# An encoder layer with 32 experts: three weight pairs kept outside the ring move from experts 3, 5 and 7 to experts 1, 2 and 3, and one written-out group of experts becomes part of the loop

**Trace summary.** How to read it: one execution, slowest core, us unless ns; L and a number is a source line. 1 busy time by engine, 2 the same in 40 slices (tenths; PEclk the granted TensorE clock), 3 DMA queues, 4 the chain that set the end, 5 groups by cost and what they waited for, 6 DMA issues and landing times.

```text
span 1221.9 us, 14630 instructions
## 1 busy us (share of the span) xinstructions
PE 1178.9 (96%) x5577; PEld 563.3 (46%) x5577; DVE 360.9 (30%) x1013; ACT 194.1 (16%) x402; POOL 21.1 (2%) x36
## 2 busy tenths in 40 slices
PE   9999999999999999999999999999999999999996
PEld 7888888887433333333333333333333333333332
DVE  4515897122322222322222223222222222222212
ACT  2222444001111111111111111111111111111112
POOL 0001011000000000000000000000000000000000
PEclk9999999999999999999999999999999999999999
DMA  9945443667899999999999999999999999999994
GB/s 305 330 138 173 156 151 133 262 255 291 325 427 427 427 428 428 428 427 428 428 428 429 428 429 429 427 429 429 429 429 428 428 429 429 429 428 428 428 427 192
DMA packets 71191, 448.98 MB, mean 367 GB/s; under 512 B 6504, under 2 KB 44012, under 8 KB 45805
## 3 DMA queue, kind: packets, MB, share of 16 engines
q1 hardware_dynamic: 67898, 446.85, 89.1%
q10 hardware_dynamic: 3251, 1.54, 0.5%
HBM read 447.29 MB, written 1.08 MB: 367 GB/s over the span
## 4 chain that ended last, share of the span: by engine, by line
PE 76%; DMA 20%; ACT 2%; DVE 1%; issue 1%; ACTq 0%; POOL 0%; SPq 0%; DVEq 0%
PE bank L842 41%; DMA ring<-in_w_mlp_dram 19%; PE bank L562 14%; PE bank L565 4%; PE bank L837 4%; PE bank L817 4%; PE bank L881 1%; PE bank L826 1%; ACT arena L1238 1%; PE bank L831 1%; PE bank L685 1%; PE bank L675 1%; PE bank L751 1%; PE bank L538 1%; PE bank L646 1%
## 5 line engine op out<-in xcount | busy, mean ns | idle before, releaser
L842 PE MATMUL bank<-ring,arena 128*64 128x512 f32 x2992 | 668.4, 595 | 22.4 <-DMA ring<-in_w_mlp_dram 19.9
L842 PEld LDWEIGHTS bank<-ring,arena 128*64 128x64 f32 x2992 | 206.4, 137 | 428.2 <-issue 380.5
L1660 DVE TENSOR_TENSOR arena<-bank,b1T 128x256 f32<-128x256 f32 x126 | 53.1, 421 | 485.8 <-PE bank L881 482.8
L562 PE MATMUL bank<-hT,ring 128*128 128x256 f32 x544 | 119.6, 379 | 0.0
L562 PEld LDWEIGHTS bank<-hT,ring 128*128 128x128 f32 x544 | 103.1, 190 | 14.3 <-issue 0.4
L1235 ACT ACTIVATE arena<-bank 128x512 f32<-128x512 f32 x32 | 19.1, 597 | 410.8 <-PE bank L842 410.8
L1646 DVE TENSOR_TENSOR arena<-bank,prmT 128x512 f32<-128x512 f32 x31 | 21.4, 691 | 181.6 <-PE bank L826 181.6
L837 PE MATMUL bank<-arena 64*128 64x512 f32 x256 | 63.6, 615 | 1.7 <-ACT arena L1283 0.9
L817 PE MATMUL bank<-xres,arena 128*64 128x512 f32 x248 | 60.0, 605 | 0.0
L565 PE MATMUL bank<-ring,hT 128*128 128x256 f32 x256 | 56.7, 379 | 0.0
L565 PEld LDWEIGHTS bank<-ring,hT 128*128 128x128 f32 x256 | 48.2, 190 | 6.3
(11 more groups left out here) (246 smaller groups left out, 704.5 us busy)
## 6 DMA issues: line engine op xcount, KB each, us to landing
ring<-in_w_mlp_dram SPq DMA_DIRECT2D x186, 2048.0 KB, 28.6
ring<-in_w_in_dram SPq DMA_DIRECT2D x24, 1024.0 KB, 11.8
ring<-in_w_mlp_dram SPq DMA_DIRECT2D x6, 1024.0 KB, 32.8
ring<-in_w_br_attn_dram SPq DMA_DIRECT2D x4, 1024.0 KB, 5.1
ring<-in_w_br_ssm_dram SPq DMA_DIRECT2D x4, 1024.0 KB, 5.1
ring<-in_w_out_dram SPq DMA_DIRECT2D x4, 1024.0 KB, 5.0
arena<-in_w_mlp_dram SPq DMA_DIRECT2D x3, 1024.0 KB, 13.1
arena<-acs_rows SPq DMA_DIRECT2D x4, 512.0 KB, 6.2
```

The costliest lines, as they stand in the source:

```text
L562: last = nc.tensor.matmul(o, w[:, k, a * P:(a + 1) * P], rhs[:, k, :], start=(k == 0), stop=(k == KD - 1))
L842: return nc.tensor.matmul(bank[b][side * CAP:(side + 1) * CAP, :], tokens, w, start=start, stop=stop, skip_group_check=True)
L1660: step(V.tensor_tensor(o, side(bank[up + b][:, :]), bias_h.to_broadcast([P, 4, CAP]), ALU.add))
```

**Old kernel.**

| | us |
|---|---|
| median of three runs | 1224.08 (1223.88 to 1226.63) |
| the profiled execution, its own time | 1223.8 |
| its span, first to last instruction | 1221.9 |
| PE busy | 1178.9 (96%) |
| VectorE busy | 360.9 (30%) |
| ScalarE busy | 194.1 (16%) |
| data moved | 448.98 MB, a mean of 367 GB/s over the span |

**Task.**

```python
def token_mixer(h, w_in, ...):
    ...
    return (g_s * br_ssm + g_a * br_attn) @ w_out

def moe_ffn(h, w_router, b_router, w_mlp1, b_mlp1, w_mlp2, b_mlp2):
    logits = (hf @ w_router + b_router).astype(jnp.float32)
    top_val, top_idx = lax.top_k(logits, TOP_K)
    top_w = jax.nn.softmax(top_val, axis=-1).astype(h.dtype)
    ...
        hm = xblk @ w_mlp1[e] + b_mlp1[e]
        gate, up = hm[:, :D_EXPERT], hm[:, D_EXPERT:]
        gate = jnp.minimum(gate, SWIGLU_LIMIT)
        up = jnp.clip(up, -SWIGLU_LIMIT, SWIGLU_LIMIT)
        act = gate * jax.nn.sigmoid(SWIGLU_ALPHA * gate) * (up + 1)
        return act @ w_mlp2[e] + b_mlp2[e]
    ...

x = x + token_mixer(rmsnorm(x, g_mix[l]), ...)
x = x + moe_ffn(rmsnorm(x, g_ffn[l]), ...)
return rmsnorm(x, g_final)
```

**Change tried.**

`UNROLLED` goes from 2 to 1, so on PE one group of four experts is written out at the start, and the loop runs from group 1 (six rounds in place of five). `AWAY_PAIRS` goes from (20, 32, 44), the third pairs of experts 3, 5 and 7, to (10, 16, 22), the fifth pairs of experts 1, 2 and 3. The list of ring pairs on SP covers two groups in place of three, and its loop starts a group earlier. The halves outside the ring lie where they lay and are loaded at the same points of the program; they are other rows of the weights.

```diff
-UNROLLED = 2
+UNROLLED = 1
 BODY = 4
 LAST_HALF = (1, 2)
-AWAY_PAIRS = (20, 32, 44)
+AWAY_PAIRS = (10, 16, 22)
 RING_PAIRS = tuple(g for g in range((UNROLLED + 1) * BODY * EXP_PAIRS) if g not in AWAY_PAIRS)
...
-        AWAY = {40: mix_only[:, :], 41: hN_row, 64: arena[:, 3856:5904], 65: arena[:, 5904:7952],
-                88: arena[:, 7952:10000], 89: hT_row}
-        AWAY_EARLY = (40, 41, 64, 65, 88)
+        AWAY = {20: mix_only[:, :], 21: hN_row, 32: arena[:, 3856:5904], 33: arena[:, 5904:7952],
+                44: arena[:, 7952:10000], 45: hT_row}
+        AWAY_EARLY = (20, 21, 32, 33, 44)
...
-            load_away(89)
+            load_away(45)
```

**Outcome.** New time over old: 1.0053, so slower.

The changed kernel takes 1230.72 us in the median of four runs (1229.09 to 1231.46), before 1223.98 in the same comparison. The ratio is 1.0053 with a 95% interval of 1.0041 to 1.0065, so 5.0 to 8.0 us slower. The forecast was 1230.5, in a range of 1227.5 to 1233.5. The profiled execution took 1230.5 us, 1.8 around its span of 1228.7.

What follows compares the result with a forecast made beforehand. The loads were taken to bound the kernel, though PE holds most of the chain. The profiled 1223.8 us plus 6.5 of empty DMA time, with code and loop at nothing, gave 1230.3, or 1230.5 for the median; range 1227.5 to 1233.5.

Steps and rivals of the forecast that it cites:

- The bound: Whole kernel: the loads set the end; a microsecond of empty DMA engines after 330 us is a microsecond at the end.
- the eleventh load: Eleventh load behind the one issued at 351.2 us: lands at 426.8 and not 420.3, 6.5 us late.
- Rival 1: Last third of the kernel: PE, not the loads, sets the end; no change, 1223.8 to 1225 us; 4%.
- The three pairs: Experts 1, 2 and 3: each issues five loads, not six, wins 2.2 us and loses 4.9; 6.5 us in all.
- the landing rule: Weight loads: each lands 4.9 us after the landing before or 7.8 us after its own issue, whichever is later.
- The single steps: Loads issued at 364.7, 391.8 and 419.0 us: engines empty for 1.2, 2.6 and 2.7 us before they land.
- The place r = 4: Fifth pair of an expert: use falls behind the ring's longest pause, 13.5 us from the issue at r = 3 to r = 5.
- Program code: Code transfers sharing the DMA engines: some four fall away; taken as 0, bounds 1.2 us less and 1.2 more.
- The loop: PE's loop, now entered at 419 us and not 528, one more round: taken as nothing, bounds zero to 7.8 us.
- Rival 3: PE's loop entry at 419 us: PE stands still with just one load in flight; up to 1237 us; 7%.
- What PE would wait for: PE's first waits for a load: near 670 and not 750 us, some three experts earlier.

Runs made afterwards that it cites:

- All early: Against the kernel before: pairs 10, 16 and 22 outside the ring, two groups still written out; 1231.08 us, 6.8 over before.
- one early: Against the kernel before: pairs 10, 32 and 44 outside the ring, two groups written out; 1227.98 us, 3.7 over before.
- two early: Against the kernel before: pairs 10, 16 and 44 outside the ring, two groups written out; 1231.08 us, 6.8 over before.
- Three in a row: Against the kernel before: pairs 44, 45 and 46, all in expert 7, outside the ring, two groups written out; 1224.59 us, 0.3 over before.
- Third pairs: Against the changed kernel: pairs 8, 14 and 20 outside the ring, not 10, 16 and 22; one group written out; 1230.19 us, 6.4 over before.
- five groups: Against the kernel before: five groups written out on PE, not two, pairs 20, 32 and 44 kept; 1228.33 us, 4.5 over before.

**Why the prediction was right, point by point.**

**The bound.** That the loads set the end, and that empty DMA time at 360 to 430 us comes out at the end unchanged, held: 6.7 us late at the eleventh load, 6.2 at the last products, 6.7 in the medians, while PE was busy throughout the stretch where it was lost. Rival 1, that PE sets the end, falls with it.

**The three pairs.** The cause held. "All early" has the loss with the second group still written out, and in "one early" and "two early" the queue runs empty where the landing rule says, load for load. "Three in a row" shows that neither the gap between issues nor the pairs as such cost anything; the loads in hand do when they run out.

**The single steps.** The prediction had 1.2, 2.6 and 2.7 us of empty time. In the trace the loads behind the empty queue land 6.3, 6.5 and 6.3 us after the one before, so 1.4, 1.6 and 1.4 us, and between them two loads in a full queue are late, the one at 376.8 by 0.9 us and the one at 403.9 by 1.5. The delay in the full queue comes first and eats what would have been empty. Only the last empty queue counts for the sum, as the prediction said, and so the sum was right with two of the three steps too large.

**The place r = 4.** The prediction made something of the longest pause of the ring. The sum didn't use it, and the third pairs (6.4 us) show that it doesn't matter.

**Program code.** Costed at nothing, with 1.2 us either way. In the change both bounds came true at once: the late landing of before at 548.7 us has no like, and a new one comes at 444.6, behind the last empty queue. They cancel. Over all traces here the queue ran empty 13 times behind 350 us; 12 times a load that landed 6 to 16 us later was 0.6 to 1.5 us late. Before, in which it never runs empty, has one such load in the 850 us behind 350.

The starts of the code transfers (queue q8) in the ten traces show what these loads have in common. Behind 350 us 29 loads land 0.5 us or more late without an empty queue, and 27 of them land 2 to 6 us after a code transfer began. While the experts run from written-out code, and in the first round of the loop, one such transfer comes with each expert, mostly 26 to 30 us apart, so by chance about one load in seven would lie there. Ten of the 27 follow the first transfer after an empty queue. Thirteen follow the eighth transfer after one that had made an earlier load late: in before those that began at 330.0 and 546.2 us, in "all early" those at 437.8 and 1114.0. Four follow neither. In the change the eighth transfer after that of 439.6 comes when the last load has landed, and no second late load is seen. "Third pairs" doesn't fit: its two late loads follow no transfer. So nearly every late load goes with a code transfer, and "five groups" shows that more written-out code costs time. That it is the first and the eighth transfer was read from the traces afterwards: no run tests it, and its reason stays open. All other code transfers delay no load by 0.5 us.

**The loop.** Taken as nothing, and it is nothing on PE: 15.65 us across the entry and across the round's end. Rival 3, a halt at the entry when only one load is in flight, would have shown in the first of these. The Trainium skill (Runtime: NRT & Kernel Launch, "Instruction fetch mechanics") has a fetch stall for a branch to code that isn't loaded, as one reason to prefer full unrolling. The trace shows no such stall, and no code transfer on q8 from 530 to 1110 us of the changed kernel, while the loop branches back; more unrolling was the dearer way here, with 2.0 to 4.9 us more for five groups.

**What PE would wait for.** First waits near 670 us were forecast; a load enters the chain at 699, two experts earlier than before (752), not three.

**What was luck.** The profiled execution began its experts 1.8 us late and had a tail 1.2 us shorter. Neither can be put down to the change: the late start comes from the mixer's first unit, and the tail is between 17.5 and 18.8 us in all ten traces. They nearly cancel in the span; the medians carry such scatter too. It is luck, too, that the late load that fell away and the one that came in are of the same size. The rule for landings has no such loads in it, and in "one early" and "two early", where more of them stand behind the last empty queue, the same rule was 2.5 and 3.0 us short.

No version tried beats before. Behind 330 us it has no empty queue, so by this account another place for its three pairs has nothing to win.

**What to carry to other kernels.**

When a kernel goes from a stretch that compute paces to one that loads pace, spare buffers are worth their bytes only if they are spent after the loads have fallen behind by as much; spent while the ring is still full, they free no place, the queue runs empty, and the time is lost for good although compute waits for nothing. The time from issue to landing tells how much is in hand: what it has over that of a load with nothing ahead can be taken away, and the busy tenths won't show it. Written-out code in a stretch where the DMA engines are full isn't free (4.5 us for three groups more); a loop of the same body cost nothing here.

**What was not expected of the hardware.**

With loads queued, one of 2 MB lands every 4.9 us, but now and then one lands 0.6 to 1.5 us late. In 27 of 29 cases a transfer of program code had begun 2 to 6 us before. Most code transfers delay no load; the first one after an empty queue and the eighth one after a late load are those that mostly did (23 of the 27). Running empty once cost 3.7 us in "one early" (2.4 to 5.4), where the empty time was 1.2, with four such loads behind it. More program code in the full stretch made more of them, seven where before has one. The rule for landings leaves all this out, and is short by 1 to 3 us for it.
